# Expert rows of pairs 2 to 6 returned by permutation turns into a turned sum, in a four-layer mixer and MoE step

**Profiler page.** How to read it: one execution, slowest core, us unless ns; L and a number is a source line. 1 busy time by engine, 2 the same in 40 slices (tenths; PEclk the granted TensorE clock), 3 DMA queues, 4 the chain that set the end, 5 groups by cost and what they waited for, 6 DMA issues and landing times.

```text
span 1752.0 us, 20206 instructions
## 1 busy us (share of the span) xinstructions
PE 1665.5 (95%) x8226; PEld 834.8 (48%) x8226; DVE 605.4 (35%) x1327; ACT 369.8 (21%) x744; POOL 99.2 (6%) x156
## 2 busy tenths in 40 slices
PE   5999999899999999999999999999999999999997
PEld 3443433367544333334774433435787554433332
DVE  1142323300533233130066332314233895422333
ACT  2131111110332111021201211103232662311111
POOL 0000000000000000000000000000000871000000
PEclk9999999999999999999999999999999999999999
DMA  9999999987859999998746999999874584899995
GB/s 389 397 421 425 424 425 424 416 324 283 325 200 426 425 423 424 424 369 342 282 149 257 426 424 424 424 424 376 320 266 145 152 280 165 306 410 424 425 424 234
DMA packets 103825, 614.06 MB, mean 350 GB/s; under 512 B 8144, under 2 KB 8416, under 8 KB 52400
## 3 DMA queue, kind: packets, MB, share of 16 engines
q1 hardware_dynamic: 97072, 586.78, 82.6%
q0 software_dynamic: 6656, 25.91, 4.7%
HBM read 608.34 MB, written 4.33 MB: 350 GB/s over the span
## 4 chain that ended last, share of the span: by engine, by line
PE 74%; DMA 13%; DVE 7%; ACT 4%; issue 2%; SPq 0%; POOL 0%; DVEq 0%; ACTq 0%; POOLq 0%
PE psum L1209 22%; PE psum L643 13%; PE psum L650 10%; PE psum L1254 10%; DMA ring<-in_moe_w_up 7%; PE psum L1279 5%; PE psum L756 3%; DMA ring<-in_ada_w 3%; PE psum L681 3%; DMA arena<-in_moe_w_up 2%; ACT arena L1631 1%; PE psum L1186 1%; DVE arena L2127 1%; ACT arena L1579 1%; PE psum L1232 1%
## 5 line engine op out<-in xcount | busy, mean ns | idle before, releaser
L1209 PE MATMUL psum<-ring,arena 128*64 128x512 f32 x1152 | 255.1, 597 | 8.8 <-DMA ring<-in_moe_w_up 8.8
L643 PE MATMUL psum<-at,ring 128*128 128x256 f32 x1024 | 225.3, 382 | 3.4 <-ACT at L1417 3.4
L643 PEld LDWEIGHTS psum<-at,ring 128*128 128x128 f32 x1024 | 194.9, 191 | 31.5 <-ACT at L1417 3.5
L650 PE MATMUL psum<-ring,at 128*128 128x512 f32 (+1 forms) x416 | 172.3, 569 | 3.6 <-ACT at L1417 3.2
L2188 DVE TENSOR_TENSOR arena<-arena,psum 128x512 f32<-128x512 f32 x32 | 34.0, 1063 | 372.4 <-PE psum L1209 372.4
L1209 PEld LDWEIGHTS psum<-ring,arena 128*64 128x64 f32 x1152 | 83.2, 137 | 165.7 <-issue 165.7
L1209 PE MATMUL psum<-arena 128*64 128x512 f32 x512 | 144.4, 598 | 7.0 <-DMA acc<-in_moe_w_up 6.1
L1279 PE MATMUL psum<-arena 128*128 128x512 f32 x256 | 118.3, 605 | 10.5 <-ACT arena L1631 4.5
L650 PEld LDWEIGHTS psum<-ring,at 128*128 128x128 f32 x416 | 75.2, 190 | 87.8 <-issue 83.5
L1254 PE MATMUL psum<-arena 128*64 128x512 f32 x448 | 115.3, 595 | 0.0
L1970 DVE COPY_PREDICATED arena<-of_late,psum 128x512 f32<-128x512 int32 x56 | 40.8, 729 | 196.7 <-ACT arena L1624 195.1
(11 more groups left out here) (328 smaller groups left out, 1886.8 us busy)
## 6 DMA issues: line engine op xcount, KB each, us to landing
ring<-in_ada_w SPq DMA_DIRECT2D x48, 2048.0 KB, 13.3
ring<-in_moe_w_gate SPq DMA_DIRECT2D x40, 2048.0 KB, 24.5
ring<-in_moe_w_up SPq DMA_DIRECT2D x32, 2048.0 KB, 20.9
ring<-in_moe_w_down SPq DMA_DIRECT2D x24, 2048.0 KB, 23.0
arena<-in_moe_w_down SPq DMA_DIRECT2D x24, 2048.0 KB, 27.6
arena<-in_moe_w_up SPq DMA_DIRECT2D x16, 2048.0 KB, 19.2
ring<-in_ssd_w_in SPq DMA_DIRECT2D x12, 2048.0 KB, 11.0
arena<-in_moe_w_gate SPq DMA_DIRECT2D x8, 2048.0 KB, 26.7
```

The costliest lines, as they stand in the source:

```text
L643: last = nc.tensor.matmul(dst, slot(k)[:, c, m * P:(m + 1) * P], src[:, c, :], start=(c == 0), stop=(c == nk - 1))
L650: last = nc.tensor.matmul(dst, src[:, c0 + c, s * P:(s + 1) * P], slot(k)[:, wc0 + c, 0:cols], start=(start and c == 0), stop=(stop and c ...
L1209: last = nc.tensor.matmul(ps[b][e * CAP:(e + 1) * CAP, :], rows, block_rows[:, c, :], start=(h == 0 and c == 0), stop=(h == 1 and c == 3))
```

**Old kernel.**

| | before |
|---|---|
| median of 3 runs | 1762.89 us |
| the profiled execution, its own time | 1753.75 us |
| its span | 1752.0 us |
| TensorE busy | 1665.5 us, 95% |
| VectorE busy | 605.4 us, 35% |
| ScalarE busy | 369.8 us, 21% |
| chain that ended last | TensorE 74%, DMA 13%, VectorE 7%, ScalarE 4% |
| scatter products (L1279) | 256 records, 605 ns each |
| gate multiply of a scattered 128x512 block on VectorE (L2197) | 112, 680 ns each |
| add of a block to `hid` on VectorE (L2201) | 112, 692 ns each |
| read from HBM | 608.34 MB, 350 GB/s over the span |

**Task.**

```python
def hier_moe(h, w_gr, b_gr, w_er, b_er, w_gate, w_up, w_down):
    t = h.reshape(-1, D_MODEL)
    ...
    combine = jnp.einsum('tk,tke->te', w, sel)
    hg = jnp.einsum('td,edf->tef', t, w_gate)
    hu = jnp.einsum('td,edf->tef', t, w_up)
    act = jax.nn.silu(hg) * hu * combine[:, :, None].astype(t.dtype)
    return jnp.einsum('tef,efd->td', act, w_down).reshape(h.shape)

# in each layer l, for both streams
hp = hp + mp[:, 5][:, None, :] * hier_moe(...)
hs = hs + ms[:, 5][:, None, :] * hier_moe(...)
```

**Modification.**

`TURNED_PAIRS` are x = 1 to 5. For them the rows of the down product are multiplied on VectorE, as they leave PSUM, by the slot's routing weight and the residual's gate, once for each stream (`y_gated`), and then sixteen transposes with the pair's unweighted permutation as the right operand, eight for each stream, put them back to tokens with channels on partitions. VectorE adds these blocks to `sums`, in four 128x512 tiles. The slot's weight comes from four added small products of the permutation with a column of weights. Pair x = 0 starts the sums: it uses sixteen products of 128x128 with the weighted matrix, since its matrix isn't a permutation. Inside the down product of x = 6, `folded` turns the sums back with sixteen transposes and VectorE adds them to `hid`. Pairs x = 6 and 7 keep their four products each, but the gate is now multiplied in ahead of those of x = 6. ScalarE's copy of the down rows (`y_evicted`) is gone. The second half of the gather is split by stream and laid between the two halves of the scatter.

```diff
+TURNED_PAIRS = range(1, LAST - 1)
...
+        y_rows = [ysb[:, 0, :], outtmp[:, :, :].rearrange("p j n -> p (j n)")]
...
+        sums = [mats[:, MAT_AT["dft_c"]:MAT_AT["seq_ns"] + 1, :].rearrange("p m n -> p (m n)"), gaterow[:, :], adarow[:, :],
+                dtw_flat[:, 512:1024]]
...
+                    if x in TURNED_PAIRS:
+                        for s in range(S):
+                            last = nc.tensor.matmul(ps[3][:, T + 2 * s:T + 2 * s + 2], onehot[:, s, :], perm[:, 6, s, x:x + 2],
+                                                    start=True, stop=True)
...
                     for h in range(2):
                         if h and between is not None:
                             act_transposes(between)
+                        if h and between == LAST:
+                            folded()
...
+                    for h in range(2):
+                        dst = bank(row_bank(x, 2 * s + h), 4, P)
+                        for c in range(4):
+                            rows = y_rows[s][:, (4 * h + c) * P:(4 * h + c + 1) * P]
+                            to = ghT[:, x % 2, s * P:(s + 1) * P]
+                            if x:
+                                last = nc.tensor.transpose(dst[:, c, :], rows, to)
+                            else:
+                                last = nc.tensor.matmul(dst[:, c, :], rows, to, start=True, stop=True)
+                        last.then_inc(out_mm, 1)
+
+                def folded():
+
+                    pe.wait_ge(out_added, 4 * (LAST * (n + 1) - 1))
+                    pe.wait_ge(xg_ev, 2 * PAIRS * (n + 1))
+                    pe.wait_ge(xg_merged, MERGES * (n + 1))
+                    for i in range(4):
+                        for c in range(4):
+                            last = nc.tensor.transpose(bank(fold_bank(i), 4, P)[:, c, :], sums[i][:, c * P:(c + 1) * P], mat("ident"))
+                        last.then_inc(fold_mm, 1)
...
                         down_product(x - 1, x)
                         if x < LAST:
                             gather(x + 1, 0)
-                        scatter(x - 1)
+                        scatter(x - 1, 0)
+                        if x < LAST:
+                            gather(x + 1, 1, [0])
+                        scatter(x - 1, 1)
+                        if x < LAST:
+                            gather(x + 1, 1, [1])
...
-                def y_evicted(x):
-
-                    act.wait_ge(slot_done, AT[n, f"D{x}.1"] + 1)
-                    A(ysb[:, 0, :].rearrange("p (j n) -> p j n", j=2), psum[:, 6:8, :], ACT.Copy).then_inc(y_ev, 1)
...
+                def y_gated(x):
+
+                    dve.wait_ge(slot_done, AT[n, f"D{x}.1"] + 1)
+                    dve.wait_ge(gt_ev, PAIRS * n + x + 1)
+                    rows = psum[:, 6:8, :].rearrange("p j n -> p (j n)")
+                    for s in range(S):
+                        if x in TURNED_PAIRS:
+                            w = T + 2 * s
+                            last = V.scalar_tensor_tensor(y_rows[s], rows, ghT[:, x % 2, w:w + 1], gate[:, 1, s, :], ALU.mult, ALU.mult)
+                        else:
+                            last = V.tensor_tensor(y_rows[s], rows, gate[:, 1, s, :], ALU.mult)
+                        last.then_inc(y_ev, 1)
...
                 def add_rows(x, i):
 
-                    G = PAIRS * n + x
-                    s, j = divmod(i, 2)
-                    cols = slice(j * 512, (j + 1) * 512)
-                    dve.wait_ge(out_mm, 4 * G + i + 1)
-                    V.tensor_tensor(outtmp[:, j, :], ps[row_bank(x, i)][:, :], gate[:, 1, s, cols], ALU.mult).then_inc(out_scaled, 1)
-                    dve.wait_ge(out_scaled, 4 * G + i + 1)
-                    if x:
+                    dve.wait_ge(out_mm, 4 * (LAST * n + x) + i + 1)
+                    rows = ps[row_bank(x, i)][:, :]
+                    if x == LAST - 1:
+                        s, j = divmod(i, 2)
+                        cols = slice(j * 512, (j + 1) * 512)
+                        dve.wait_ge(fold_added, 4 * n + i + 1)
+                        last = V.tensor_tensor(hid[:, s, cols], hid[:, s, cols], rows, ALU.add)
+                    elif x:
                         dve.wait_ge(out_added, 4 * (LAST * n + x - 1) + i + 1)
-                    V.tensor_tensor(hid[:, s, cols], hid[:, s, cols], outtmp[:, j, :], ALU.add).then_inc(out_added, 1)
+                        last = V.tensor_tensor(sums[i], sums[i], rows, ALU.add)
+                    else:
+                        last = V.tensor_copy(sums[i], rows)
+                    last.then_inc(out_added, 1)
```

More of the change, by code:

```diff
@@ L228, in build @@
         onehot_w = carve(1280, S, P)
-        ghT = carve(1536, 3, T)
+        ghT = carve(1536, 2, T + 8)
         ysb = carve(2304, 1, D)
-        ygated = [ysb, carve(4352, 1, D)]
+        y_rows = [ysb[:, 0, :], outtmp[:, :, :].rearrange("p j n -> p (j n)")]
         sgl = carve(3328, 1, FF)
@@ L235, in build @@
         squares = [carve(10240, 1, D), carve(4352, 1, D)]
-        vactT = adarow[:, :].rearrange("p (c n) -> p c n", c=FF // P)
+        vactT = carve(1024, FF // P, P)
+        sums = [mats[:, MAT_AT["dft_c"]:MAT_AT["seq_ns"] + 1, :].rearrange("p m n -> p (m n)"), gaterow[:, :], adarow[:, :],
+                dtw_flat[:, 512:1024]]
         finalg = carve(0, 1, D)
@@ L362, in build @@
         out_scaled, out_added = sem("out_scaled"), sem("out_added")
+        last_mm, fold_mm, fold_added = sem("last_mm"), sem("fold_mm"), sem("fold_added")
         v_go, v_w, v_gu, v_sg, v_act = sem("v_go"), sem("v_w"), sem("v_gu"), sem("v_sg"), sem("v_act")
@@ L400, in row_bank, with fold_bank @@
         def row_bank(x, i):
-            return {LAST - 1: (4, 5, 0, 1), LAST: (2, 3, 4, 5)}.get(x, (6, 7, 1, 2))[i]
+            return {LAST - 1: (4, 5, 0, 1), LAST: (2, 3, 4, 5)}.get(x, (1, 2, 6, 7))[i]
+        def fold_bank(i):
+            return (0, 1, 4, 5)[i]
         def block_of(w, rows0, cols):
@@ L1152, in turned_weights @@
                     for s in range(S):
-                        last = nc.tensor.transpose(bank(3, S, P)[:, s, :], onehot_w[:, s, :], mat("ident"))
+                        turned = onehot if x in TURNED_PAIRS else onehot_w
+                        last = nc.tensor.transpose(ps[3][:, s * P:(s + 1) * P], turned[:, s, :], mat("ident"))
+                    if x in TURNED_PAIRS:
+                        for s in range(S):
+                            last = nc.tensor.matmul(ps[3][:, T + 2 * s:T + 2 * s + 2], onehot[:, s, :], perm[:, 6, s, x:x + 2],
+                                                    start=True, stop=True)
                     last.then_inc(gt_mm, 1)
@@ L1172, in gather_first, with gather @@
                     turned_weights(0)
-                def gather(x, t):
+                def gather(x, t, streams=range(S)):
                     pe.wait_ge(onehot_ready, PAIRS * n + x + 1)
-                    for s in range(S):
+                    for s in streams:
                         if s:
@@ L1187, in gather @@
                         last.then_inc(xg_mm, 1)
-                    if t:
+                    if t and S - 1 in streams:
                         turned_weights(x)
@@ L1222, in up_product @@
                     if x >= 2:
-                        pe.wait_ge(out_scaled, 4 * (PAIRS * n + x - 2) + 3)
+                        pe.wait_ge(out_added, 4 * (LAST * n + x - 2) + 1)
                     pair_rows(x, "U", 1)
@@ L1229, in act_transposes @@
                     if x >= 2:
-                        pe.wait_ge(out_scaled, 4 * (PAIRS * n + x - 2) + 4)
+                        pe.wait_ge(out_added, 4 * (LAST * n + x - 2) + 2)
                     for c in range(FF // P):
@@ L1236, in down_product @@
                     pe.wait_ge(actT_ev, PAIRS * n + x + 1)
-                    pe.wait_ge(y_ev, LAST * n + x)
-                    if 2 <= x < LAST:
-                        pe.wait_ge(out_scaled, 4 * (PAIRS * n + x - 2) + 2)
+                    pe.wait_ge(y_ev, S * (LAST * n + x))
+                    if 1 <= x < LAST:
+                        pe.wait_ge(out_added, 4 * (LAST * n + x))
                     k = AT[n, f"D{x}.0"]
@@ L1260, in down_product, with scatter @@
                         last.then_inc(slot_done, 2)
-                def scatter(x):
+                def scatter(x, s):
                     G = PAIRS * n + x
-                    if x < LAST:
-                        pe.wait_ge(y_ev, LAST * n + x + 1)
+                    pe.wait_ge(y_ev, S * (LAST * n + x) + s + 1)
                     pe.wait_ge(gt_ev, G + 1)
[L1268 to L1271, removed]
+                    pe.wait_ge(actT_ev, G + 2)
@@ L1272, in scatter @@
                     if x:
-                        pe.wait_ge(out_scaled, 4 * G)
+                        pe.wait_ge(out_added, 4 * (LAST * n + x))
+                    if x == LAST - 1:
+                        pe.wait_ge(fold_added, 4 * (n + 1))
+                        for j in range(2):
```

(75 more changed lines are left out.)

**Forecast.** The prediction took the always full weight stream to bound the MoE stages, so savings ahead gain nothing; added work of 3 x 2.5 + 1.2, about 8.7 us, taken as 7 us, gave 1770 us, range 1761 to 1776 us.

**Outcome.** Change in run time: +1.1%.

The changed kernel is slower. Its median is 1781.76 us (1776.36 to 1782.15, 4 runs) beside 1762.71 us for the kernel before (1758.8 to 1763.78, 4 runs): 19 us more, a ratio of 1.0113 with a 95% interval of 1.0093 to 1.0133.

The account below looks back on a forecast made before the run.

Parts of the forecast that it names:

- The stream of weights sets the end of a stage: MoE stages: the full weight stream bounds them, so 24 us saved ahead of pair 8's up weights becomes waits, nothing gained.
- The saving of a turned pair: MoE scatter: 3.70 us becomes about 2.5 us of transposes and small products, saving 1.2 us a pair, 6 us a layer.
- The fold on the path: Behind pair 8's up weights: sixteen turns, 2.2 us, plus about 0.3 us for VectorE's gated rows, in layers 2, 3, 4.
- turns in a row come closer together: In the fold: transposes may follow faster than their groups' lengths say, so 7 us was taken instead of about 8.7 us.
- Layer 1 hides half of it: End of layer 1: the next wait, for modulation weights, hides 1.25 us of the 2.5 us added on the path.
- 3 x 2.5 + 1.2, about 8.7 us: Whole kernel: 2.5 us added in each of layers 2, 3 and 4, plus 1.2 us in layer 1; 7 us taken.

**Why the prediction was wrong.**

The forecast was 1770 us with a range from 1761 to 1776 us; the kernel took 1781.76 us. Its direction held, the size didn't.

**The main cause of the measured outcome.** The change saves TensorE time where it doesn't count, and adds it where it does. It costs about 19 us, most of it by two causes. The first is the place of TensorE's code. The added turns moved the later code so that the jump over the overflow code (for tokens beyond an expert's 64 slots, of which there are none), right ahead of each layer's last down product, came to lie at the edge of a block of code in layer 2 and close to one in layer 3. TensorE stood without instructions for 4.83 and 1.22 us, and the clock fell to its lower level (1.2 GHz) behind the first gap. With nothing changed but 166 waits added at the start, which move the code, both gaps vanished, and the loss against the kernel before fell from 19.1 to 12.1 us, although the added waits themselves brought a start that was 3.3 us late. The stretch from layer 2's first gather to layer 3's, which holds the long gap, fell from 449.9 to 444.3 us, where the kernel before takes 439.7 us. In the kernel before, 184 added waits that put its jumps at such edges made gaps of 3.97 and 1.40 us and a loss of 16.1 us (3.8 us of it late start), while 256 waits, one whole block, made no gap and left 1.2 us beside their late start of 11.1 us. The second cause is the fold, the sixteen turns that bring the sums back to `hid`, as it stands behind the stage's last wait for weights. With it moved ahead of that wait, the changed kernel with its code shifted by the 166 waits was 7.7 us faster, and the loss fell from 12.1 to 4.4 us, the late start included.

**The stream of weights sets the end of a stage: right.** The forecast said that all that the turns save turns into waits for the up weights of pair 8. The last wait for them in layer 4 grew from 0.24 to 2.71 us, and the stretch from the stage's first gather to that product stayed at 192.6 and 192.9 us, with the DMA share at 1.01 in the stretches read of both kernels.

**The saving of a turned pair: right in kind.** Forecast 1.2 us for a step, measured 1.1 us (26.32 for 27.41 us). Pair 1, which uses sixteen small products, took 4.00 us for 3.70 us; the forecast didn't count it, and it lies ahead of the wait as well.

**The fold on the path: right, a little over-sized.** Forecast 2.2 us for the turns and 0.3 us for VectorE's gated rows in each of three layers; measured 1.75 and 0.21 us, 5.9 us for the three. The forecast's own guess that turns in a row come closer together was right. Its 0.3 us took the two multiplies for 128x512 blocks of 0.68 us; they are 128x1024, 1.22 us each, but the scatter's first half waits for the first of them alone. Moving the fold gave more than this, 7.7 us: about 3 us of it came ahead of layer 2's first gather, and the up products of pair 8 in layers 2 and 3, at 8.78 us before the move, took 7.09 us.

**Layer 1 hides half of it: it hid all.** The forecast left 1.2 us of the fold on the path in layer 1, behind a wait of 1.25 us for layer 2's modulation weights. The product that had waited there started at 347.42 us before and the one in its place at 347.04 us after, so the term of 1.2 us was nothing. The up product of pair 8 had started 0.8 us earlier (307.07 for 307.90 us).

**The step that failed** is the sum itself, "3 x 2.5 + 1.2, about 8.7 us", of which 7 us were taken. It counted only durations of instructions that the change names. It had no term for the gaps in which TensorE has no code, which with the half clock behind the first came to 8.2 us in the profiled execution, and none for stretches at half clock elsewhere, whatever brings them: 5.1 us at the head of layer 4's mixer and 1.7 us in an up product of layer 4. Those gaps were not in the trace of before, but what they rest on was there to see: code loads on a queue of their own on the profile's page, and in the kernel a jump over unused code in each layer's tail. As the Trainium skill, "Runtime: NRT & Kernel Launch", "Instruction fetch mechanics", says, a branch breaks the fetch in sequence; the gaps at the jumps and their absence after a shift of the code agree.

**What stays open.** The half clock at the head of layer 4 is not shown to belong to the change. It also came in the kernel before with 256 added waits, which has no gap, and in two traces of the changed kernel without a gap, though not in the one with 166 waits alone. In which runs the clock falls there was not settled, nor why the same code places gave a gap in layer 3 of the kernel before with 46 added products (184 instructions) and none with 184 added waits. The changed kernel with its code shifted by 42 small products, which also has no gap, was 17.5 us slower than the kernel before, no clear gain on the 19.1 us; it kept 12.4 us beside its late start of 5.2 us, against about 9 us with the waits. So the share of the code's place in the 19 us is known only to about 6 to 10 us, and only if a late start stays to the end. In the changed kernel with the 166 waits and the fold moved it did not: its work began 2.8 us late, and it was 0.6 us behind at layer 2's first gather.

**What to carry to other kernels.**

Where a stage ends on a stream that is always full, work saved ahead of its last block gains nothing, and work added behind that block costs its full length. So put added work ahead of the wait, which covers it; moving the fold by one product cut the wait in layer 4 from 2.71 to 0.80 us. After any change to an engine's instruction count, look in the timeline for idle time with the releaser "issue" near jumps, in the parts that the change did not touch too, and move the code by some instructions before judging the change.

**What the runs showed of the hardware.**

- The gap at a jump took 3.66 to 4.83 us of TensorE's time in four cases and 1.22 to 1.40 us in two, with the weight stream at its limit. In all six a load of TensorE's code had begun 3.2 to 3.5 us ahead of the product that ended the gap.
- A wait on a semaphore that is already reached isn't free for TensorE's queue. With 184 such instructions its first product started at 23.30 us and with 256 at 31.26 us: 7.96 us for 72 more, 0.11 us each.
- Waits of like length didn't always cost the clock. Behind a wait of 2.71 us for the up weights of pair 8 in layer 4 the product took 8.78 us in the changed kernel and 7.09 us in the one with 166 added waits. The Trainium skill, "TensorE: Matmul & The Clock Gate", Part 1, gives two levels, 1.2 and 2.4 GHz; the stretches at 0.50 and 1.00 agree.
